# Prompt attention of a hybrid decoder layer: the gate multiply of the first query tile moves from VectorE to GpSimd

**Profiler page.** One profiled execution on the slowest core, in us unless ns is written; L12 is line 12 of the kernel. 1 busy time (PEld: TensorE's weight loads), 2 busy tenths in 40 slices (PEclk: granted clock), 3 DMA queues, 4 the chain that ended last, 5 costly groups with the idle time before them and its releaser, 6 DMA issues.

```text
span 968.7 us, 17136 instructions
## 1 busy us (share of the span) xinstructions
PE 895.4 (92%) x6878; PEld 749.4 (77%) x6878; DVE 346.0 (36%) x814; ACT 361.0 (37%) x748; POOL 328.9 (34%) x263
## 2 busy tenths in 40 slices
PE   2899999899977998887889999999999999999998
PEld 0545867687744545765679899999999999999997
DVE  2306414334748885633421453222222222300001
ACT  4115043513344786544242453333333333121120
POOL 0031230402359100433526454333333332425240
PEclk9799989999989999999899999999999999999999
DMA  9932442307455500783818322333333322342430
GB/s 315 348 151 88 157 147 87 135 1 185 116 175 148 151 2 1 220 253 95 212 45 273 76 66 88 87 89 88 88 87 88 89 87 83 83 122 76 131 84 24
DMA packets 129480, 117.29 MB, mean 121 GB/s; under 512 B 13923, under 2 KB 107812, under 8 KB 129172
## 3 DMA queue, kind: packets, MB, share of 16 engines
q1 hardware_dynamic: 124682, 100.64, 34.6%
q0 software_dynamic: 4720, 15.55, 5.1%
HBM read 110.88 MB, written 9.45 MB: 124 GB/s over the span
## 4 chain that ended last, share of the span: by engine, by line
PE 82%; DVE 6%; DMA 4%; ACT 3%; issue 2%; POOL 1%; SPq 1%; DVEq 0%; ACTq 0%; POOLq 0%
PE bank L1559 15%; PE bank L1560 15%; PE bank L1561 15%; PE bank L912 6%; PE bank L1023 3%; PE bank L1244 3%; PE bank L1005 3%; PE bank L991 3%; PE bank L998 3%; DMA z<-in_w_ada_dram 2%; PE bank L1361 2%; PE bank L957 2%; PE bank L1331 1%; POOL room_r L788 1%; PE bank L1039 1%
## 5 line engine op out<-in xcount | busy, mean ns | idle before, releaser
L1560 PE MATMUL bank<-feat_r,ring_r 128*128 128x272 f32 x672 | 193.7, 288 | 0.0
L1559 PE MATMUL bank<-qk_r,ring_r 128*128 128x272 f32 x672 | 193.5, 288 | 0.0
L1561 PE MATMUL bank<-qk_r,ring_r 128*128 128x272 f32 x672 | 193.2, 288 | 0.0
L881 POOL TENSOR_TENSOR ring_r<-ring,ring_r 128x1024 fp32r<-128x1024 f32 x44 | 108.9, 2478 | 146.6 <-ACT ring_r L2001 146.6
L1561 PEld LDWEIGHTS bank<-qk_r,ring_r 128*128 128x128 f32 x672 | 126.5, 188 | 0.0
L1559 PEld LDWEIGHTS bank<-qk_r,ring_r 128*128 128x128 f32 x672 | 126.3, 188 | 0.0
L1560 PEld LDWEIGHTS bank<-feat_r,ring_r 128*128 128x128 f32 x672 | 126.0, 187 | 0.0
L2001 ACT ACTIVATE ring_r<-ring 128x1024 fp32r<-128x1024 f32 x44 | 46.2, 1052 | 90.1 <-DMA ring<-in_w_gate_dram 88.8
L858 POOL DMA_DIRECT2D z<-in_cache_kv_dram x64 | 34.2, 536 | 117.8 <-PE bank L912 78.8
L2609 DVE SCALAR_TENSOR_TENSOR z<-bank,conv,z 128x511 f32<-128x511 f32 x22 | 16.5, 750 | 133.8 <-ACT z L2028 133.8
L912 PE MATMUL bank<-cs,room 128*128 128x128 f32 (+3 forms) x296 | 42.3, 286 | 18.9 <-DMA room<-in_nsa_norm_dram 11.6
(11 more groups left out here) (478 smaller groups left out, 2008.9 us busy)
## 6 DMA issues: line engine op xcount, KB each, us to landing
ring<-in_w_ada_dram SPq DMA_DIRECT2D x8, 2048.0 KB, 8.9
ring<-in_w_up_dram SPq DMA_DIRECT2D x22, 512.0 KB, 3.8
ring<-in_w_gate_dram SPq DMA_DIRECT2D x22, 512.0 KB, 3.8
ring<-in_w_in_dram SPq DMA_DIRECT2D x3, 2048.0 KB, 9.1
room<-in_cache_kv_dram SPq DMA_DIRECT2D x32, 192.0 KB, 3.5
ring<-in_cache_kv_dram SPq DMA_DIRECT2D x27, 192.0 KB, 4.7
z<-in_w_ada_dram SPq DMA_DIRECT2D x2, 2048.0 KB, 20.4
z<-in_cache_kv_dram POOLq DMA_DIRECT2D x64, 64.0 KB, 4.7
```

Source lines behind the costliest of these rows:

```text
L881: pool.tensor_tensor(rounded(low), low, high_part(high), ALU.subtract).then_inc(u_split, 1)
L1559: pe.matmul(dst, rounded(high), rounded(x_high), start=first, stop=False)
L1560: pe.matmul(dst, rounded(high), rounded(x_low), start=False, stop=False)
L1561: return pe.matmul(dst, rounded(low), rounded(x_high), start=False, stop=last)
```

**Timings so far.**

- median of 3 runs: 966.14 us (961.53 to 969.94)
- the profiled execution: span 968.7 us
- TensorE: 895.4 us busy (92%)
- ScalarE: 361.0 us busy (37%)
- VectorE: 346.0 us busy (36%)
- GpSimd: 328.9 us busy (34%)
- chain of waits, by engine: TensorE 82%, VectorE 6%, DMA 4%, ScalarE 3%

**Computes.**

```python
def _masked_softmax(s, mask):
    s = jnp.where(mask, s, -BIG)
    p = jax.nn.softmax(s, axis=-1)
    return jnp.where(mask, p, 0.0)

# window branch (the selected branch has the same form), prompt tokens
s = einsum('btgrd,bkgd->btgrk', q, kw) * NSA_DH ** -0.5 - slopes * d
o_w = einsum('btgrk,bkgd->btgrd', _masked_softmax(s, ok), vw)
gates = jax.nn.sigmoid(ng).reshape(B, T, 3, NSA_KV_GROUPS, NSA_REP, 1)
o_n = gates[:, :, 0] * o_c + gates[:, :, 1] * o_s + gates[:, :, 2] * o_w
```

**Change tried.** For t = 0 the gate multiply is issued by GpSimd, behind the stores of its list and ahead of the `gdec` load; VectorE issues only the reciprocal and signals it on `i_ok`. TensorE's transposes and ScalarE's reuse of the buffer wait on the semaphore of whichever engine multiplied that unit. Everything else stays.

```diff
+        def scaled(u):
+
+            on_pool = [ATT[n][2] == 0 for n in range(u + 1)]
+            return (fp_ok, sum(on_pool)) if on_pool[u] else (f_ok, u + 1 - sum(on_pool))
@@ GpSimd
             for b in range(NB):
                 pool.dma_start(win_s[0, b, WIN - TS:WIN].rearrange("t a g d -> t (a g d)"),
                                z[b * TS:(b + 1) * TS, QT, Z_KW:Z_NG]).then_inc(st, 16)
+
+            for n in range(0, NU // 2, QT):
+                r, br, t, _ = ATT[2 * n]
+                pool.wait_ge(i_ok, n // QT + 1)
+                for u in (2 * n, 2 * n + 1):
+                    head = (1 + br) * G * R + ATT[u][3] * R + r
+                    pool.tensor_scalar(sc[u % 8][:, 0:P], sc[u % 8][:, 0:P], sfac[:, u % 8:u % 8 + 1],
+                                       gates[:, t, head:head + 1], ALU.mult, ALU.mult).then_inc(fp_ok, 1)
 
             pool.wait_ge(st_gate, 16 * NB)
             pool.wait_ge(st_gla, 32)
@@ TensorE, transposes
-                    pe.wait_ge(f_ok, u + 1)
+                    pe.wait_ge(*scaled(u))
@@ ScalarE, exponentials
                     if u >= 8:
-                        a.wait_ge(f_ok, u - 7)
+                        a.wait_ge(*scaled(u - 8))
@@ VectorE, gated(n)
                 v.wait_ge(e_ok, 2 * n + 2)
+                if t == 0:
+                    v.reciprocal(sfac[:, f:f + 2], srs[:, f:f + 2]).then_inc(i_ok, 1)
+                    return
                 link(v.reciprocal(sfac[:, f:f + 2], srs[:, f:f + 2]))
```

More of the change, by code:

```diff
@@ L438, in hybrid_layer @@
             sem, ("hb_free", "hb_ok", "s_out", "s_ok", "e_ok", "f_ok", "t_out", "ta_ok", "td_ok"))
-        pv_out, op_out, osq_ok, ov_ok, ss_out, orr_ok, mg_t = map(
-            sem, ("pv_out", "op_out", "osq_ok", "ov_ok", "ss_out", "orr_ok", "mg_t"))
+        pv_out, fp_ok, osq_ok, ov_ok, ss_out, orr_ok, mg_t = map(
+            sem, ("pv_out", "fp_ok", "osq_ok", "ov_ok", "ss_out", "orr_ok", "mg_t"))
         ld_k = [[sem(f"ld_k{n}{h}") for h in range(2)] for n in range(2)]
@@ L446, in hybrid_layer @@
         mgs_ok, mxq_ok = map(sem, ("mgs_ok", "mxq_ok"))
-        gs_ok, init_ok = sem("gs_ok"), sem("init_ok")
+        i_ok, init_ok = sem("i_ok"), sem("init_ok")
         ld_w = [sem(f"ld_w{k}") for k in range(2)]
```

**Outcome.** Change in run time: +1.7%.

The changed kernel took 981.38 us (median of 6 runs, 975.38 to 987.48) against 965.30 us for the kernel before (6 runs, 961.53 to 969.94): a ratio of 1.0168, 95% interval 1.0125 to 1.0210, or some 16 us slower. Measured again, beside the experiments, it was 1.0155 (1.0095 to 1.0215). Each ratio compares only executions in the faster of the chip's two states, which leaves out most in the kernel with the wait alone, five of twelve. The profiled execution's span is 985.8 us against 968.7 us, 17.1 us more.

What follows compares the result with a forecast made beforehand. From 304 to 376 us it took TensorE, VectorE and ScalarE as a ring, TensorE waiting most for VectorE's gate multiply. Losses of 13.8 + 5.5 + 1 = 20.3 us gave 986.5 us, range 979 to 995.

Steps and rivals of the forecast that it cites:

- The stall of the first pair: First pair's multiply stands behind GpSimd's bias tiles and stores, ready at about 318.4 us, 13.8 us later.
- The delay reaches the end: After the attention TensorE sets the pace, so the first pair's 13.8 us delay stays in the whole time.
- The lower clock after the stall: TensorE, idle for 13 us at the first pair, may restart at a lower granted clock: 1 us.
- The other seven pairs: Pairs after the first: VectorE goes on some 0.6 us later each, 4 us over seven; taken as 5.5 us.
- a reserve for a dearer form: Other seven pairs: if GpSimd's two-operation form takes 1.0 us a tile, 9 us instead of 4; 5.5 taken.
- about 0.1 us of slack a pair: Other seven pairs: second unit ready at 312.35, TensorE turned it at 312.44, so about 0.1 us is slack.
- Nothing gained on VectorE: Attention: 4.8 us of work leaves VectorE, but its next step copies the same pair's transposes, so it waits for GpSimd.
- The 14.7 us: From 304 to 376 us, what TensorE waits for most: VectorE's gate multiply, 14.7 us.
- The sum of 20.3 us: Whole kernel: 13.8 us first pair, 5.5 us other seven pairs, 1 us clock, added to the time before.

Runs made afterwards that it cites:

- the kernel with the wait alone: The kernel before, all multiplies on VectorE, but the first pair's waits until GpSimd has issued nineteen stores and a small memset; ratio 1.0119.
- the kernel that differs in the form alone: The changed kernel with only the first pair's gate multiply put back on VectorE, GpSimd keeping the other seven with two operations; ratio 1.0031.

**Why the prediction was right, and where its sum was off.**

The main cause of the measured loss of some 16 us (965.3 to 981.4 us) is a place in a list. GpSimd runs in order, and the moved multiplies were put behind eight bias tiles and nineteen stores that keep it busy until 316.2 us of the profile, while the first pair's reciprocal is ready at 303.5 us. TensorE waited 12.98 us for the first of them, and all three engines of the attention stood still. Of the 17.1 us between the two profiles, 12.7 us are this stall and 4.2 us the lower clock at which TensorE worked behind it. Two measurements show it from both sides. With every multiply left on VectorE and only a wait for GpSimd's stores put ahead of the first one, the stretch that holds the first two pairs took 39.2 us, where it takes 22.6 us in the kernel before and 39.5 us in the changed one (one profile each; the whole kernel took 1.0119 of the time before, 1.0071 to 1.0168, which by itself is less than the whole loss). With all the multiplies on GpSimd, but the first two pairs' placed before and between the stores, it took 23.4 us, and the whole kernel 0.9997 of the time before (0.9966 to 1.0028).

- **The stall of the first pair.** The prediction read it from GpSimd's timeline and VectorE's row and gave 13.8 us. Measured, the multiply began 12.66 us later from the start of its stage (23.73 against 11.07 us). The mechanism was right. Both tiles were ready 12.9 us later, 0.9 us less than said. Half of that is the tile's price, taken as 0.66 us and measured at 0.45 us (the 0.66 us were the mean of twenty tiles of two shapes, of which the median one took 0.60 us); the other half is the list, which was through 0.4 us sooner. TensorE goes on with the first finished tile.
- **The delay reaches the end.** Right: the 588.4 us that follow the attention became 588.5 us, so nothing took it up.
- **The lower clock after the stall.** Said as a possibility of 1 us; it is four times that. The granted clock was 0.50 to 0.56 from 316 to 329 us, against 1.00 before the change, and from the first transposes to the first product with values TensorE took 15.3 us (15.0 in a second profile) in place of 11.1. With 28 matmuls that serve nothing put into the wait, the clock stayed at 1.00 and this took 11.0 us, so the clock is 4.0 to 4.3 us. The Trainium skill, in "TensorE: Matmul & The Clock Gate", Part 1, says that an idle TensorE goes to 1.2 GHz and returns to 2.4 GHz after sustained work. These traces agree: 0.50 in the stall, 1.00 again from 329 us on, and 1.00 throughout where TensorE was kept busy.
- **The other seven pairs.** Put at 0.6 us each, 5.5 us with a reserve for a dearer form; measured, the six that lie behind the stall cost 65.3 - 64.8 = 0.5 us, 0.08 us each. This term was the sum's largest error. Two things were mis-sized. GpSimd's two tiles take 0.88 us, not 1.3 to 2.0 us, against VectorE's 0.61 us; and TensorE reaches these transposes only 0.84 us after starting the scores ahead of them, which absorbs most of the difference. The prediction granted about 0.1 us of slack a pair, counted from the second finished tile, but the transposes start with the first: in the changed kernel they still start 0.85 us after the scores and take 0.54 us in place of 0.44.
- **Nothing gained on VectorE.** Right, and now measured: leaving seven pairs' multiplies out altogether changed the rest of the attention by 0.1 us and the kernel by a factor of 1.0014 (0.9986 to 1.0041). VectorE's next step is the copy of the same pair's transposes, for which it waits on TensorE. The 14.7 us that the prediction read as TensorE's longest wait mislead here: they are waits of TensorE's weight loads, which overlap its matmuls, for the tiles of t = 0 and t = 1 together. The matmuls themselves waited 3.5 us for these multiplies.

The sum of 20.3 us is 4 us above the measured 16.1 us of the medians, and 3 us above the 17.1 us of the two profiles. By the profiles the stall was over by 1 us, the seven pairs over by 5 us and the clock under by 3 us. That the total lies as near as it does is in part luck: the two largest errors point in opposite directions.

What the prediction did not see is that the second pair stood behind the stores as well. With the first pair alone put back on VectorE, GpSimd's multiply of the second pair came 24.3 us into the stage, right behind the last store, and the stretch took 28.5 us in place of 22.6 us. With the second pair back on VectorE too it took 25.4 us, so that wait was 3.1 us; the rest went with a lower clock that TensorE had from earlier in the stage (0.60 in place of 0.96). The changed kernel hides it, since its first stall lasts longer than the stores.

**What to carry to other kernels.**

When work moves to an engine that runs in order, its price is first the place in that engine's list: add up what stands ahead of it at the moment when the data is ready, for the first use and for the next ones too, and put the long stores behind or between the new work. Busy time saved on an engine is worth only what its next step can do with it: here that step waited for TensorE's scores, and a kernel with the work left out altogether would have told that before any move. A stall on the critical path costs more than its length when TensorE is the engine that stands still: about 13 us here brought another 4 us at the lower clock.

**What the runs showed of the hardware.**

GpSimd's multiply of a 128x128 tile by one column took 0.602 us, and by two columns 0.45 us (0.448 in the changed kernel, 0.452 in the kernel that differs in the form alone): the form with more arithmetic was the faster one, with the same tiles and the same place in the list. The reason was not looked into. The Trainium skill gives, in "GPSIMD Engine Reference", section 3.1, GpSimd as 1.96 times slower than VectorE in its elementwise example, a two-input add. No run here has that form; the two-column multiply of a 128x128 tile took 0.448 us against 0.344 us on VectorE, 1.3 times, and for it the measured ratio holds.

Single profiled spans mislead at this size. The attention stage began anywhere from 280.3 to 292.9 us, in stages that no kernel of the study changed: the kernel with the first pair back on VectorE has a span of 966.7 us, 2.0 us below the 968.7 us of the kernel before, although its attention is 6.5 us longer, because its stage began 8.5 us earlier. The granted clock has a part in this scatter. The first long group of sixteen matmuls after 41 us took 9.35 us in one execution and 7.10 us in another, and the same four microseconds of the attention stage (8 to 12 us into it) ran at 0.96 in one and at 0.59 in another. Stretches cut at the same two instructions agreed to 0.1 us where the clock did.
